# Retention scores as one 384-column operand, the sample read transposed, and steps moved in every engine's order

**Trace summary.** The page is one execution under the profiler, slowest core; times in us unless marked ns, Lnnn a source line. Parts: engine busy times, 40 slices in busy tenths (PEclk is TensorE's granted clock), DMA queues, the critical chain, the costliest instruction groups (busy, mean ns, idle before and its releaser), DMA issues.

```text
span 613.8 us, 11885 instructions; the slowest of 8 cores (608.3 to 613.8 us)
## 1 busy us (share of the span) xinstructions
PE 589.0 (96%) x3911; PEld 524.4 (85%) x3911; DVE 449.3 (73%) x668; ACT 355.7 (58%) x568; POOL 126.2 (21%) x139
## 2 busy tenths in 40 slices
PE   8989999999999998999899999999999988999996
PEld 8979998999999988999799999999996665666663
DVE  4679466677758775777789877757668756999982
ACT  5554235434553446557577666656465677988870
POOL 0143031302240222023425554530020100000000
PEclk9998999999999999999899999999999998999999
DMA  7894153553555262363899977756627986899970
GB/s 218 233 319 154 35 158 119 178 167 111 166 196 172 62 209 74 106 206 126 260 332 343 324 226 220 238 176 209 214 93 234 341 275 224 248 324 341 319 276 19
DMA packets 35411, 126.52 MB, mean 206 GB/s; under 512 B 4233, under 2 KB 4510, under 8 KB 35352
## 3 DMA queue, kind: packets, MB, share of 16 engines
q1 hardware_dynamic: 33120, 118.56, 60.0%
q0 software_dynamic: 1936, 6.90, 3.5%
q10 hardware_dynamic: 296, 0.30, 0.2%
HBM read 122.97 MB, written 3.03 MB: 205 GB/s over the span
## 4 chain that ended last, share of the span: by engine, by line
PE 79%; DVE 6%; DMA 5%; issue 4%; ACT 3%; POOL 1%; SPq 0%; DVEq 0%; ACTq 0%; POOLq 0%
PE ps L1008 22%; PE ps L1009 11%; PE ps L1001 10%; PE ps L1003 10%; PE ps L1002 10%; DMA w_raw<-in_wr 3%; PE ps L1010 3%; PE ps L1047 3%; PE ps L1046 3%; DMA row_raw<-in_xrow 2%; DVE w_lo L1476 1%; PE ps L1365 1%; ACT w_hi L643 1%; PE ps L1071 1%; PE ps L1254 1%
## 5 line engine op out<-in xcount | busy, mean ns | idle before, releaser
L1476 DVE TENSOR_TENSOR w_lo<-w_raw,w_hi 128x1024 fp32r<-128x1024 f32 x77 | 97.6, 1270 | 28.0 <-ACT w_hi L643 27.8
L643 ACT ACTIVATE w_hi<-w_raw 128x1024 fp32r<-128x1024 f32 x78 | 82.0, 1053 | 34.9 <-DMA w_raw<-in_wr 10.8
L1476 DVE TENSOR_TENSOR lo<-raw,hi 128x1024 fp32r<-128x1024 f32 x48 | 57.8, 1219 | 6.3 <-ACT hi L643 6.1
L1008 PE MATMUL ps<-x2g,hi 128*128 128x392 f32 x182 | 54.5, 361 | 1.8 <-DVE lo L1476 1.5
L643 ACT ACTIVATE hi<-raw 128x1024 fp32r<-128x1024 f32 x48 | 49.8, 1054 | 2.1 <-PE ps L1003 1.4
L1009 PE MATMUL ps<-x2g,lo 128*128 128x196 f32 x208 | 48.8, 255 | 0.0
L1476 DVE TENSOR_TENSOR w_lo<-raw,w_hi 128x1024 fp32r<-128x1024 f32 x32 | 38.6, 1219 | 4.5 <-ACT w_hi L643 4.1
L1008 PE MATMUL ps<-x2g,w_hi 128*128 128x392 f32 x126 | 39.5, 373 | 1.4 <-DVE x2g L1480 0.8
L1009 PEld LDWEIGHTS ps<-x2g,lo 128*128 128x128 f32 x208 | 39.3, 190 | 0.0
L1001 PE MATMUL ps<-S_hi,xr_hi 128*128 128x192 f32 (+1 forms) x128 | 36.6, 286 | 1.8 <-DVE u_hl L1480 1.3
L643 ACT ACTIVATE u_hl<-ps,gain 128x192 fp32r<-128x192 f32 (+1 forms) x32 | 14.1, 447 | 39.8 <-PE ps L1003 39.8
(11 more groups left out here) (382 smaller groups left out, 1839.4 us busy)
## 6 DMA issues: line engine op xcount, KB each, us to landing
raw<-in_w SPq DMA_DIRECT2D x84, 512.0 KB, 8.2
w_raw<-in_wr SPq DMA_DIRECT2D x64, 512.0 KB, 4.3
w_raw<-in_w SPq DMA_DIRECT2D x37, 512.0 KB, 7.0
more_raw<-in_w SPq DMA_DIRECT2D x31, 512.0 KB, 11.3
row_raw<-in_xrow SPq DMA_DIRECT2D x4, 512.0 KB, 10.7
s<-in_state POOLq DMA_DIRECT2D x4, 512.0 KB, 5.9
out_st_s<-s POOLq DMA_DIRECT2D x4, 512.0 KB, 5.3
dec<-in_dec POOLq DMA_DIRECT2D x4, 384.0 KB, 4.5
```

The lines of the kernel that those rows point to most:

```text
L643: copy = lambda out, src, **kw: S.activation(out, src, ACT.Copy, **kw)
L1008: pe.matmul(out, w[0], x, start=first, stop=False)
L1476: tt = lambda out, a, b, op: V.tensor_tensor(out, a, b, op)
```

**Timings so far.**

| what | before |
|---|---|
| time, median of 3 runs | 612.33 us (611.96 to 612.66) |
| the profiled execution's own time | 615.35 us |
| its span on the slowest core (core 0) | 613.8 us; the eight cores 608.3 to 613.8 |
| TensorE busy, weight load busy | 589.0 us (96%), 524.4 us (85%) |
| VectorE, ScalarE, GpSimd busy | 449.3 us (73%), 355.7 us (58%), 126.2 us (21%) |
| mean granted TensorE clock, core 0 | 0.988 |
| retention layer | about the first 290 us |

**Task.**

```python
def step(s, inp):
    qc, kc, vc = inp
    scores = jnp.einsum('bihd,bjhd->bhij', qc, kc) * dmask[None]
    inner = jnp.einsum('bhij,bjhe->bihe', scores, vc)
    cross = jnp.einsum('bihd,bhde->bihe', qc, s) * q_dec
    s_new = s * c_dec + jnp.einsum('bjhd,bjhe->bhde', kc * k_dec, vc)
    return s_new, inner + cross
...
mu = jnp.mean(o, axis=-1, keepdims=True)
var = jnp.mean(jnp.square(o - mu), axis=-1, keepdims=True)
o = ((o - mu) * lax.rsqrt(var + EPS)).reshape(B, L, dv).astype(x.dtype)
return (jax.nn.silu(gate) * o) @ w_out, s_fin
```

**Modification.**

- In the heads after the first, `u` takes the scores' high and low parts as one operand of 2 x 192 columns (`S_hl`) by `wide`; VectorE then forms the low part of the result in two operations, by way of `u_rest`.
- The sample's read of the state (`t3`) has the state as the weights and four columns as the moving operand, so that its result comes out transposed; the ScalarE copy `os_tok` and the four transposes of `t4` are gone from TensorE, and `t4` is now GpSimd's alone.
- The order of steps is another one around `t3`, `t4`, the mean and the last head's outputs; the 14 filler products are gone.
- In the first head the row norms come after the gate's second half has been read, the norm tables are read at `scores`, the copies of the rows are spread, and some transfers of GpSimd are issued later. ScalarE takes the Silu of a gate at `scores` of the next head.
- Splits of weights are begun sooner before `o`, at the entry of both feed-forward layers, and later at two outputs.

```diff
         if h == 1:
-            steps.append(("t3", 0))
-        steps.append(("q", h + 1, 0))
-        if h:
-            steps.append(("t4", h - 1))
-        steps.append(("q", h + 1, 1))
+            steps += [("t3", 0), ("t4", 0)]
+        steps += [("q", h + 1, 0), ("q", h + 1, 1)]
         if h:
...
         if h:
-            steps += [("gate", h, 0), ("t2", h), ("gate", h, 1), ("gate", h, 2), ("t3", h), ("gate", h, 3)]
+            steps += [("gate", h, 0), ("t2", h), ("gate", h, 1), ("gate", h, 2), ("t3", h), ("t4", h), ("gate", h, 3)]
         else:
...
     h = RH - 1
-    steps += [("t4", h - 1), ("scores", h), ("gate", h, 0), ("mean", h - 1), ("u", h, 0), ("gated", h - 1), ("var", h - 1), ("u", h, 1), ("t1", h), ("mix", h - 1), ("o", h)]
-    steps += [("gate", h, 1), ("t2", h), ("gate", h, 2), ("gate", h, 3), ("t3", h), ("out", h - 1, 0), ("t4", h), ("out", h - 1, 1)]
-    steps += [("mean", h), ("gated", h), ("out", h - 1, 2), ("var", h), ("mix", h), ("out", h - 1, 3)]
+    steps += [("scores", h), ("mean", h - 1), ("gate", h, 0), ("gated", h - 1), ("u", h, 0), ("var", h - 1), ("u", h, 1), ("t1", h), ("mix", h - 1), ("o", h)]
+    steps += [("gate", h, 1), ("t2", h), ("gate", h, 2), ("gate", h, 3), ("t3", h), ("t4", h), ("mean", h), ("out", h - 1, 0)]
+    steps += [("gated", h), ("var", h), ("out", h - 1, 1), ("out", h - 1, 2), ("mix", h), ("out", h - 1, 3)]
     return steps + [("out", h, i) for i in range(KT // 2)]
...
-N_WARM, WARM_MIX, WARM_QUERIES, WARM_PAIR, WARM_NEXT, WARM_TURN, WARM_OUT = 70, 14, 9, 3, 2, 5, 6
+N_WARM, WARM_QUERIES, WARM_PAIR, WARM_NEXT, WARM_TURN, WARM_OUT = 70, 9, 3, 2, 5, 6
 BANK_SMALL = 4
...
         at[0] -= 4 * 2 * ET * NL
-        S_hi = place("S_hi", [JT, NQ + P], F32R)
-        lo_at = at[0]
-        S_lo = place("S_lo", [JT, NQ + P], F32R)
+        lo_at = at[0] + 4 * JT * (NQ + P)
+        S_hl = place("S_hl", [2, JT, NQ + P], F32R)
+        S_hi, S_lo = S_hl[:, 0, :, :], S_hl[:, 1, :, :]
         u_at = at[0]
...
                 gp.dma_start(dec[:, h % 2, :, :], A["dec"][h]).then_inc(dec_in[h % 2], 16)
+                load_state(h)
+
+            def load_state(h):
                 gp.dma_start(s0[:, h % 2, :, :], A["state"][h].rearrange("(x p) e -> p x e", p=P)).then_inc(s0_in[h % 2], 16)
...
             rotate(0, 1)
-            load_head(0)
+            gp.dma_start(dec[:, 0, :, :], A["dec"][0]).then_inc(dec_in[0], 16)
             gp.wait_ge(xg_lo_done, 2 * KT)
...
             G.tensor_copy(u_hl[:, 1, :, 0:TD], xg[:, 1, :, 0:TD].bitcast(F32)).then_inc(u_ready, 1)
-            for name, out in (("cache_k", "ck_s"), ("cache_v", "cv_s")):
-                gp.dma_start(A[out][0:WIN - TD, :], A[name][TD:WIN, :]).then_inc(kv_out, 16)
-
             for step in STEPS:
...
                 elif kind == "t1" and h == 0:
+                    load_state(0)
                     gp.wait_ge(S_lo_done, 1)
                     load_head(1)
+                    for name, out in (("cache_k", "ck_s"), ("cache_v", "cv_s")):
+                        gp.dma_start(A[out][0:WIN - TD, :], A[name][TD:WIN, :]).then_inc(kv_out, 16)
                 elif kind == "t4":
...
+            def gate_silu(h):
+                act.wait_ge(gate_pre, ET * (h + 1))
+                gate = gate_of(h)
+                S.activation(gate[:, :, :], gate[:, :, :], ACT.Silu).then_inc(gate_act, 1)
+
             def mix_first(h):
...
                     split_before(AT["gate", 0, 2] + 1)
+                    gate_second(h, step[2], chunks[0])
                     if step[2] == 2:
                         row_norms()
-                    gate_second(h, step[2], chunks[0])
-                    if step[2] == 2:
                         ahead(chunks[0])
...
                     if h == 0:
-                        for n in range(JT):
+                        copy(xr_hi[:, 0, :], row_raw[0][:, :]).then_inc(row_hi_done, 1)
+                        split_before(AT["k", 1, 0] + 1)
+                        for n in range(1, JT):
                             copy(xr_hi[:, n, :], row_raw[n][:, :]).then_inc(row_hi_done, 1)
+                    else:
+                        gate_silu(h - 1)
                     width = S_WIDTH(h)
...
                 elif kind == "u":
+                    if step[2]:
+                        ahead(AT["o", h])
                     weighted(h, step[2])
...
                     sample_values(h)
-                elif kind == "t3":
-                    act.wait_ge(os_mm, h + 1)
-                    copy(os_tok[0:TD, :], ps[0:TD, 1, :]).then_inc(os_copied, 1)
+                    S.activation(table_warm, eps, ACT.Silu)
                 elif kind == "mean":
-                    act.wait_ge(gate_pre, ET * (h + 1))
-                    gate = gate_of(h)
-                    S.activation(gate[:, :, :], gate[:, :, :], ACT.Silu).then_inc(gate_act, 1)
+                    if h == RH - 1:
+                        gate_silu(h)
                     act.wait_ge(centred, h + 1)
...
                     retention_over(act)
+                    split_before(N_MORE + EARLY)
                     stat_root(0)
...
                 last.then_inc(used, 1)
-
-            def filler(bank, n):
-
-                for _ in range(n):
-                    pe.matmul(ps[:, bank, 0:2 * P], xg[:, 0, 0, 0:P], xg[:, 0, 0, 0:2 * P], start=True, stop=True)
...
                     for t in range(JT):
-                        last = three(ps[:, bank, 0:width], (xr_hi[:, t, at], xr_lo[:, t, at]), (S_hi[:, t, 0:width], S_lo[:, t, 0:width]), t == 0, t == JT - 1)
+                        w = xr_hi[:, t, at], xr_lo[:, t, at]
+                        if h == 0:
+                            last = three(ps[:, bank, 0:width], w, (S_hi[:, t, 0:width], S_lo[:, t, 0:width]), t == 0, t == JT - 1)
+                        else:
+                            last = wide(halves(bank, NQ), w, S_hl[:, :, t, 0:NQ], t == 0, t == JT - 1)
                     last.then_inc(u_mm, 1)
...
+                pe.wait_ge(t1_done, h + 1)
                 pe.wait_ge(t2_done, h + 1)
                 pe.wait_ge(s0_in[h % 2], 16 * (h // 2 + 1))
+                for e in range(ET):
+                    rows, out = slice(P * e, P * e + P), ps[:, BANK_SMALL, T4_AT + TD * e:T4_AT + TD * e + TD]
+                    for x in range(2):
+                        pe.matmul(out, s0[:, h % 2, x, rows], qd[:, x, 0:TD], start=(x == 0), stop=False)
+                    last = pe.matmul(out, v_stk[0:STK, rows], k_stk[0:STK, DK:DK + TD], start=False, stop=True)
+                last.then_inc(os_mm, 1)
                 if h + 1 < RH:
...
                     pe.wait_ge(s_new, h)
-                pe.matmul(ps[0:STK, 1, :], k_stk[0:STK, DK:DK + STK], v_stk[0:STK, :], start=True, stop=False)
-                for x in range(2):
-                    last = pe.matmul(ps[0:STK, 1, :], qd[:, x, :], s0[:, h % 2, x, :], start=False, stop=(x == 1))
-                last.then_inc(os_mm, 1)
                 for x in range(2):
...
                 last.then_inc(upd_mm, 1)
-
-            def sample_outputs(h):
-                pe.wait_ge(os_copied, h + 1)
-                pe.wait_ge(t1_done, h + 1)
-                for e in range(ET):
-                    last = pe.transpose(ps[:, BANK_SMALL, T4_AT + TD * e:T4_AT + TD * e + TD], os_tok[0:TD, P * e:P * e + P], ident[0:TD, 0:TD])
-                last.then_inc(t4_mm, 1)
...
             do = {"q": queries, "k": keys, "gate": gate, "scores": scores, "t1": sample_scores, "u": weighted, "o": values,
-                  "t2": sample_values, "t3": sample_rows, "t4": sample_outputs, "mean": mean, "var": variance, "out": out, "norm": input_norm}
+                  "t2": sample_values, "t3": sample_rows, "mean": mean, "var": variance, "out": out, "norm": input_norm}
             pe.wait_ge(ones_set, 1)
...
             for step in STEPS:
-                if step[0] not in ("gated", "mix"):
+                if step[0] not in ("t4", "gated", "mix"):
                     do[step[0]](*step[1:])
...
                     at = slice(TD, TD + S_WIDTH(h))
-                    stt(u_hl[:, 1, d, at], ps[:, bank, 0:S_WIDTH(h)], g_col(G_RET, d), u_hl[:, 0, d, at].bitcast(F32), ALU.mult, ALU.subtract).then_inc(u_lo_done, 1)
+                    lo, hi = u_hl[:, 1, d, at], u_hl[:, 0, d, at].bitcast(F32)
+                    if h == 0:
+                        stt(lo, ps[:, bank, 0:S_WIDTH(h)], g_col(G_RET, d), hi, ALU.mult, ALU.subtract).then_inc(u_lo_done, 1)
+                    else:
+                        rest = u_rest[:, d % 2, :]
+                        ch.link(stt(rest, halves(bank, NQ)[:, 0, :], g_col(G_RET, d), hi, ALU.mult, ALU.subtract))
+                        stt(lo, halves(bank, NQ)[:, 1, :], g_col(G_RET, d), rest, ALU.mult, ALU.add).then_inc(u_lo_done, 1)
                     if h + 1 < RH and d % 2:
...
                         scores_lo(0)
-                elif kind == "norm":
-                    norm_tables()
                 elif kind == "gate":
```

(31 more changed lines are left out.)

**After the run.** New time over old: 1.0125, so slower.

The changed kernel takes 619.78 us (median of 4 runs, 619.14 to 620.6) where the kernel before takes 612.14 us: a ratio of 1.0125, with a 95% interval of 1.0108 to 1.0143. It is slower by 7.6 us. The forecast was 604.8 us.

What follows compares the result with a forecast made beforehand. TensorE was taken to bound the retention part, the first 290 us. The terms 4.3 - 1.2 + 2 + 1 + 1 + 1 gave 8.1 us, cut to 7.5 us for later hand-overs: 604.8 us, range 601 to 609 us.

Steps and rivals of the forecast that it cites:

- The sample read: State read in each retention head: eight short products take perhaps 1.9 us, saving 0.3 us a head, 1 us in all.
- The wide scores: Retention heads after the first: 96 product groups each 0.045 us shorter, 4.3 us less, with 1.2 us back as waits.
- the way to the other side: VectorE's two operations per tile cost 1.5 to 2 us in three heads; ends near 614 us; chance of slower 0.04.
- The order of the last head: End of retention: fillers and mix wait go, 2 us; table and square move ahead of the last weighted sums, 1 us.
- The start: First head: the gate tile is read before the row norms, against a 2.8 us TensorE wait; credited 1 us.
- The feed-forward entry: Earlier weight splits at the feed-forward entry may give or cost 0.5 us; taken as 0.
- the delay of 3 us: Ahead of the feed-forward norm, three more splits delay the first pairs by 3 us; part of the slower case, chance 0.04.

**Why the prediction was wrong.**

The main cause of the measured outcome is TensorE's clock. The change gave TensorE less to do, and the products that are left ran at half speed for longer: on the mean core the retention layer loses 13.2 us to the lower clock where the kernel before loses 1.7 us. That is 11.5 us more, beside 8.6 us by which the feed-forward layer starts later. Of the 13.2 us, 6.0 us lie behind the new sample reads, 5.1 us in the last head and its outputs behind longer stalls, and 2.1 us at the start. The step of the prediction that failed is its pricing as a whole: it took work and waits at the full clock and had no term for the clock behind them. From these figures the layer would have been about 3 us shorter than before with the clock as it was (an estimate, 11.5 less 8.6 us), well short of the 7.5 us forecast.

**The sample read (forecast: 0.3 us a head less; failed in sign).** The step read the four 512-column products as 1.88 us of busy time, and counted eight short products where there are twelve. These rows of the last head in the kernel before tell the cost by their starts:

```profile
264.89 0.39 PE L1141 MATMUL ps<-v_stk,k_stk 68*68 68x512 f32 x1
265.12 1.88 PE L1143 MATMUL ps<-s,qd 128*68 128x512 f32 x4
266.44 1.03 PE L1146 MATMUL ps<-v_stk,k_stk 68*128 68x512 f32 x2
```

The old read takes 1.3 us and a 0.23 us product before it, and the new one 2.15 us. With the transposes and their hand-over gone the way from read to read is still shorter while the clock holds: in the kernel before with the new read alone by 0.5, 1.0 and 0.2 us, so the saving that was forecast was there, but by luck, as the products by their starts take longer (2.15 us against 1.9 us with the four transposes) and the time came from the hand-over. But the twelve products of four columns, each behind the load of a full set of weights, are followed by a fall of the clock in 25 of 32 cases, and the old ones in none. The profile calls TensorE busy for all of it (3.00 of 3.00 us), and the granted clock goes from 0.97 to 0.50. In the kernel before, with the new read alone, it fell behind 9 of 16 reads, and the mean over the cores' spans rose by 1.8 us. With 68 columns in place of 4, the same number of products and the same 2.15 us, it fell behind none of 16, and that mean went from 614.7 to 611.2 us in the changed kernel (on two chips). The Trainium skill, "TensorE: Matmul & The Clock Gate", "Part 1: The HAM clock gate", says that the gate has two levels, set by how busy the engine has been recently; the changed kernel's trace agrees on the levels (0.50 and 1.00), and here the clock fell behind stretches in which the profile has TensorE busy throughout.

**The wide scores (forecast: 4.3 us less, 1.2 us of it back; the mechanism right in two heads, the price mis-sized in the third).** In the second and third head they bring 1.0 and 0.7 us. In the last head the same products, in the kernel before with nothing else changed, bring 2.2 us of loss: VectorE and ScalarE have the norm of the head before between the tiles there (a square, a table load of 1.28 us, a reciprocal of 1.38 us), a ring of three banks holds only three tiles, and two VectorE operations to a tile free the first bank later. The wait is 2.42 us where it was 1.32, and the clock fell behind it on all eight cores, where it fell on none before. Alone, the wide scores made the kernel before slower by 0.39%; limited to the second and third head they left it at 0.9992 of its time. The prediction named VectorE's load as the way to the other side, but gave a slower kernel a chance of 4%, and looked for it in all heads alike instead of in the one where the other work stands.

**The order of the last head (forecast: 3 us less; failed).** Moving the mean ahead of the gate put ScalarE's square and table load before the gate's read-out, in a ring where the gate's bank is the next one wanted: TensorE waited 3.3 us where it had waited 1.3 us, and the clock fell from 243 to 246 us on the slowest core. These rows of the changed kernel show the chain (square, table load, the gate's tile read by ScalarE and then VectorE, TensorE's next product):

```profile
236.06 0.86 ACT L792 ACTIVATE S_f<-o_t 128x784 f32<-128x784 f32 x1 [2.04 <-DVE o_t L1476]
236.94 1.28 ACT L793 ACT_TABLE_LOAD   x1
...
239.29 0.31 ACT L643 ACTIVATE k_t<-ps 128x196 f32<-128x196 f32 x1
...
240.63 0.35 DVE L1476 TENSOR_TENSOR k_t<-k_t,ps 128x196 f32<-128x196 f32 x1
...
241.12 0.41 PE L1016 MATMUL ps<-S_hl,xr_hi 128*128 128x384 f32 x1 [3.26 <-DVE k_t L1476]
```

At the end the reciprocal went ahead of the read-out of the output tiles, and TensorE waited 1.6 us for those, with another fall behind (0.50 from 288 to 293 us). The 14 fillers of 1.85 us had kept TensorE at work there; what they do for the clock was not tried by themselves. With the old order and the fillers put back the mean over the cores' spans fell from 614.7 to 612.0 us; with that and 68 columns the ratio fell from 1.0125 to 1.0040.

**The start (forecast: 1 us less; failed).** TensorE waited 2.8 us for the gate's reader on the slowest core; it now waits 2.6 us for the norm's operand, which VectorE has ready at 42.0 us where it had it at 41.7, and then 2.4 us for the low part of the scores, which VectorE makes later. From first scores to first weighted sums it is 27.4 us against 26.4 on the mean core. No run isolates this.

**The feed-forward entry (forecast: 0; too little).** From the first feed-forward product to the end the changed kernel is 3.5 us faster, and the delay of 3 us ahead of it that the prediction feared did not come. The wait of 1.5 us for a low part of the weights in the first pairs is gone, and so are falls of the clock at 509 to 514 us that six of the eight cores of the kernel before had. The kernels with the old splits have 317.0 to 317.7 us there and those with the new ones 313.9 to 314.7 us, whatever else they change; that it is the splits was not tried by themselves.

The three repairs together (68 columns, old last head, wide scores in two heads) take the changed kernel to 610.67 us, 0.9949 of the time before. So the size of the saving that was forecast was not there either: what is left of the change then is worth 2.5 us of time, or 4.0 us on the mean core, not 7.5.

**What to carry to other kernels.**

Price a change to TensorE's work twice: by its length, and by what the granted clock does behind it. Products of four columns, each behind a full weight load, were followed by the lower clock here in 25 of 32 cases although TensorE was 100% busy in the profile; where an operand has idle copies that fit in the time of the weight load, let them stream along. Before shortening products that feed a small ring of banks, ask in each stage what else stands between the tiles on the readers' engines: a shorter product there only makes the wait longer, and a wait of 2 to 3 us can cost another 1.7 or 3.4 us of clock.

**What the runs showed of the hardware that was not expected.**

- Twelve products of 4 columns and the same twelve of 68 columns take the same 2.15 us; the profile lists them as 20 products with 20 weight loads (one in fp32 as two), 0.11 us apart; behind the first the granted clock fell in 25 of 32 cases, behind the second in none of 48 in two kernels and in 2 of 32 in a third.
- The loss from a fall comes in portions: 1.7 us or 3.4 us of TensorE time, at 0.21 us for a product that otherwise takes 0.11.
- Not every stall brings a fall. At 40 to 42 us core 0 of the changed kernel waits 2.6 us and keeps the clock; core 0 of the kernel before waits 2.8 us there and loses 3.4 us. From one core to the next the same program falls in different places, which spreads the cores' spans (608.3 to 613.8 us before, 611.8 to 618.7 us after), and the slowest core, which sets the time, is late by more than the mean.
